# Mixture-of-experts block on one core: order of GpSimd's two indirect transfers in the expert loop

**Profile.** The page is one execution under the profiler, slowest core; times in us unless marked ns, Lnnn a source line. Parts: engine busy times, 40 slices in busy tenths (PEclk is TensorE's granted clock), DMA queues, the critical chain, the costliest instruction groups (busy, mean ns, idle before and its releaser), DMA issues.

```text
span 2063.1 us, 32251 instructions
## 1 busy us (share of the span) xinstructions
PE 1995.1 (97%) x7915; PEld 1190.9 (58%) x7916; DVE 1179.8 (57%) x1969; ACT 681.5 (33%) x1144; POOL 390.6 (19%) x478
## 2 busy tenths in 40 slices
PE   6999999999999999999989999999999999999998
PEld 3444446774444444454456666666666666666665
DVE  3117799884540111256356677866666676678764
ACT  4002215550022000121034444643444454445442
POOL 4000002120000000012012333323233333233232
PEclk9999999999999999999999999999999999999999
DMA  7111002000103001314147788987777787789972
GB/s 220 41 41 41 1 30 67 0 0 12 49 31 122 31 31 39 120 51 184 58 147 248 250 271 296 363 267 231 240 237 241 231 303 251 250 282 342 325 257 37
DMA packets 82332, 321.85 MB, mean 156 GB/s; under 512 B 15088, under 2 KB 31600, under 8 KB 57200
## 3 DMA queue, kind: packets, MB, share of 16 engines
q1 hardware_dynamic: 52272, 243.76, 30.9%
q0 software_dynamic: 27712, 69.13, 14.6%
q10 hardware_dynamic: 2304, 8.39, 1.0%
HBM read 294.21 MB, written 56.62 MB: 170 GB/s over the span
## 4 chain that ended last, share of the span: by engine, by line
PE 91%; DMA 3%; issue 2%; DVE 2%; ACT 1%; SPq 0%; ACTq 0%; DVEq 0%
PE ps L388 23%; PE ps L894 16%; PE ps L405 15%; PE ps L923 5%; PE ps L826 5%; PE ps L800 5%; PE ps L375 4%; PE ps L912 3%; PE ps L329 3%; PE ps L346 3%; PE ps L812 3%; DMA main<-w_up 2%; PE ps L986 1%; PE ps L339 1%; PE ps L395 1%
## 5 line engine op out<-in xcount | busy, mean ns | idle before, releaser
L405 PE MATMUL ps<-main,bias_t 128*128 x736 | 335.6, 599 | 13.4 <-issue 13.1
L894 PE MATMUL ps<-main,wring 128*128 128x512 f32 x768 | 330.4, 592 | 0.6 <-DVE main L527 0.6
L388 PE MATMUL ps<-w_hi,x_hi 128*128 (+1 forms) x752 | 303.6, 404 | 9.7 <-issue 8.3
L433 DVE TENSOR_TENSOR w_lo<-main,w_hi (+1 forms) x256 | 296.0, 1217 | 8.0 <-ACT w_hi L427 8.0
L388 PE MATMUL ps<-w_hi,x_lo 128*128 (+1 forms) x752 | 294.9, 392 | 0.0
L388 PE MATMUL ps<-w_lo,x_hi 128*128 (+1 forms) x752 | 294.2, 391 | 0.0
L427 ACT ACTIVATE w_hi<-main (+1 forms) x256 | 256.7, 1059 | 18.7 <-SPq L269 18.1
L894 PEld LDWEIGHTS ps<-main,wring 128*128 128x128 f32 x768 | 145.8, 190 | 184.0 <-issue 183.2
L765 POOL DMA_INDIRECT out<-wring,bias_t x92 | 158.0, 1717 | 395.1 <-DVE wring L1400 260.2
L405 PEld LDWEIGHTS ps<-main,bias_t 128*128 128x128 f32 x736 | 132.4, 190 | 155.7 <-issue 155.6
L590 DVE TENSOR_TENSOR x_lo<-ps,x_hi 128x512 fp32r<-128x512 f32 x188 | 121.0, 685 | 79.8 <-ACT x_hi L456 79.7
(11 more groups left out here) (172 smaller groups left out, 2263.6 us busy)
## 6 DMA issues: line engine op xcount, KB each, us to landing
main<-w_gate SPq DMA_DIRECT2D x64, 1024.0 KB, 5.2
main<-w_up SPq DMA_DIRECT2D x64, 1024.0 KB, 8.1
main<-w_down SPq DMA_DIRECT2D x64, 1024.0 KB, 9.9
wring<-w_in SPq DMA_DIRECT2D x12, 1024.0 KB, 5.3
main<-x SPq DMA_DIRECT2D x16, 512.0 KB, 6.5
wring<-w_in SPq DMA_DIRECT2D x3, 2048.0 KB, 7.9
main<-w_o SPq DMA_DIRECT2D x1, 4096.0 KB, 15.6
h_rows<-hr_t ACTq DMA_DIRECT2D x8, 512.0 KB, 2.8
```

The lines of the kernel that those rows point to most:

```text
L388: mm = pe.matmul(ps[2 + par][:, :], xp[:, cols], gu_cols(wp, e, k), start=(k == 0 and i == 0), stop=(k == KD - 1 and i == 2))
L405: mm = pe.matmul(ps[4 + n][:, :], hsT2[par][:, P * k:P * k + P], dn_cols(e, k, n), start=(k == 0), stop=(k == KF - 1))
L433: dve.tensor_tensor(w_lo[:, bass.ds((e % 2) * GU + j * PIECE, PIECE)], raw_gu[:, bass.ds((e % NGU) * GU + j * PIECE, PIECE)], w_hi[:, bass ...
L894: mm = pe.matmul(ps[2 * (it % 2) + b][:, :], gchunk(slot, part, m)[:, k, :], src[:, k, 512 * n:512 * n + 512], start=(k == 0), stop=(k == ...
```

**Timings so far.**

| | us |
|---|---|
| median of 3 runs | 2059.6 (2056.6 to 2060.45) |
| the profiled execution's own time | 2064.98 |
| its span | 2063.1 |
| TensorE matmul busy | 1995.1 (97%) |
| VectorE busy | 1179.8 (57%) |
| ScalarE busy | 681.5 (33%) |
| GpSimd busy | 390.6 (19%) |
| scatter-adds, 92 of them, GpSimd busy | 158.0 |
| mean granted TensorE clock | 0.994 |

**Computes.**

```python
    def expert_block(args):
        tok, w, e = args
        xb = h_pad[tok]
        y = (jax.nn.silu(xb @ w_gate[e]) * (xb @ w_up[e])) @ w_down[e]
        return y * w[:, None].astype(y.dtype)

    yb = lax.map(expert_block, (slot_tok.reshape(n_blocks, DISPATCH_BLOCK),
                                slot_w.reshape(n_blocks, DISPATCH_BLOCK), block_expert))
    routed = jax.ops.segment_sum(yb.reshape(n_slots, d), slot_tok, num_segments=n + 1)[:n]
```

**Change tried.** GpSimd's body for block b did: copy the token numbers of block b aside; issue the gather of block b+4; wait for y of block b and for the scatter-add of b-1; issue the scatter-add of block b. Now the gather of block b+4 stands behind the scatter-add of block b. The waits inside `gather` move with it, and the copy of the next body comes behind it.

```diff
@@ -752,7 +752,6 @@
                 named, returns = to_i[:, u % 2:u % 2 + 1], pool.to_reg(b + 1)
 
                 pool.tensor_copy(named, idx_i[:, u:u + 1]).then_inc(s["to_ready"], 1)
-                gather(pool, b + 4, u, last_token)
 
                 copied, before = pool.to_reg(b + 2), pool.to_reg(16 * b)
                 pool.wait_ge(s["acc_first"], 16 * NT // 2)
@@ -765,6 +764,7 @@
                 pool.indirect_dma_start(out, bass.IndirectOffsetOnAxis(ap=named, axis=0),
                                         y_sb[u % 2], None, bounds_check=last_token, oob_is_err=False, compute_op=ALU.add
                                         ).then_inc(s["y_out"], 16)
+                gather(pool, b + 4, u, last_token)
 
             all_blocks(pool, nblk, body)
             pool.wait_ge(s["y_out"], ((nblk + 3) // 4) * 64)
```

**Effect.** The edit hardly moved the run time (+0.25%).

The change made the kernel slower by a quarter of a per cent: median 2066.1 us (2063.2 to 2070.1, 12 runs) against 2060.98 us of before (12 runs beside it), ratio 1.0025, interval 1.0016 to 1.0035. One of the 12 runs of before took 3463.23 us; it is left out of the ratio and moves that median by 0.15 us. The profiled execution took 2066.26 us, span 2064.4 us, a typical one.

The account below looks back on a forecast made before the run. TensorE was taken to set the time in the expert loop, about 10.8 us a block, with nothing removed. About 1 us for one or two late blocks gave 2059.6 + 1 = 2060.6 us, range 2051 to 2074.

Parts of the forecast that it names:

- the sum: Whole kernel: 0 on the path for most blocks, about 1 us for one or two late ones, 2059.6 + 1 = 2060.6 us.
- The step that the gather's rows land 4.5 us before they are wanted: Gather of block b+4: rows there at 1623, wanted about 1627.5; even the slowest landing, 11.1 us, leaves about 1.5 us.
- The strongest way to the other side: Late scatter-add or busy queue holds gather 3 us more; ten blocks wait about 2 us, 2080 us; slower by over 0.2%: 0.33.
- the rest of TensorE's idle time: Expert loop, TensorE busy 952.84 of 980 us: the rest, mostly late weights and issue time, is untouched by GpSimd's order.
- The step that the scatter-add does not start earlier: GpSimd's scatter-add of block b: VectorE's copy of y releases it in both orders, so it starts no earlier.
- The step that VectorE will wait some tens of microseconds more for the copy of the indices: VectorE's wait for GpSimd's index copy: 19.3 us grows by a few tens of microseconds, nearly all absorbed.
- The step that GpSimd waits less for the last scatter-add: GpSimd's 62.7 us wait for the scatter-add may shorten, as one clear of the gather may land sooner; off the path.

**Why the prediction was right, and where its steps missed.**

The prediction was 2060.6 us, within 2051 to 2074, with "within 0.2%" as the likeliest (0.48) and "slower by over 0.2%" as the second (0.33). The measured 2066.1 us lies in the range, but in the second case: 0.25%, or 5.1 us, over before, where 1 us was forecast. That it lies so near is partly luck: the change moved three terms of 6 us each, which the sum did not have, and one of them has the other sign.

**The main cause.** In the two stages with a new expert in nearly every block (the dense stages), the gather behind the scatter-add lands too late for TensorE's transposes. Over 90 blocks of the loop, against the trace of before that lies nearer to that kernel's median (span 2058.4 us): transposes that wait for the gather +5.8 us (seven blocks); gaps between the transposes and the down product +6.0 us (57 blocks instead of 45); waits ahead of the gate and up products −6.5 us. That is +5.3 us, and the medians differ by 5.1 us. Of the gaps, 4.2 us stand in the same seven blocks: TensorE's load of the expert number for the down product comes behind the transposes in its program, and starts only when their wait is over. So the late gather costs 10.0 us, and 1.8 us more come from blocks that did not wait.

These other gaps are the same load, slow: with the change it takes over 0.6 us in 49 of their 50 blocks. It takes 0.30 us undisturbed; in the two traces of before it takes 0.68 to 1.32 us in all 89 blocks with a gap. It is slow only where it starts 2 to 4.5 us after a scatter-add.

Three changes of the kernel bear this out. With half of the weight bytes the two orders are 1.6 us apart (2064.85 and 2066.41 us), and no transpose waits. With the gather still behind y, but issued ahead of the scatter-add and of its wait for the last one, no transpose waits and the kernel takes 2047.82 us. With TensorE's load of the expert number moved ahead of the slot products, the gaps are gone and the change is no longer slower: 2040.22 us against 2043.59 us for the order of before, with overlapping intervals. There the transposes wait 9.4 us for the gather, and the order of before waits 15.1 us ahead of gate and up. So without the additional gaps, the late gather is paid for by the weight waits that vanish.

**The step that the gather's rows land 4.5 us before they are wanted, about 1.5 us with the slowest landing.** Right in the ordinary stages, where no transpose waits. Wrong where the loads are dense. The step took the landing from all blocks, and the start from one ordinary block. In the dense stages a scatter-add takes about 10 us to land, each waits for the last, and the gather stands behind it: it starts up to 5.9 us after VectorE's copy of y began, instead of 3.6 us, and lands in up to 12.3 us. The chain of the kernel after, in the second dense stage (start, us, what):

```profile
1901.45 10.94 DMA out<-wring,bias_t
...
1913.35 10.20 DMA out<-wring,bias_t
...
1924.52 10.85 DMA out<-wring,bias_t
```

and TensorE there, with the wait for the rows and then a gap:

```profile
1926.59 0.35 PE L365 MATMUL ps<-slot_tab,bias_t 128*128 x8
1927.43 1.09 PE L375 MATMUL ps<-cst,wring 128*128 128x128 f32 x8 [0.48 <-DMA wring<-h_rows,bias_t]
1928.79 1.55 PE L405 MATMUL ps<-main,bias_t 128*128 x3 [0.27 <-issue]
```

Seven transposes wait, 5.8 us in all, where the sum had 1 us. The strongest way to the other side named just this, ten blocks at 2 us, 20 us in all; it came at 0.8 us a block, and 1.4 us with the gap behind it. What it did not name are the weight waits that went.

**The step that failed: the rest of TensorE's idle time, "mostly late weights and issue time", is nothing that the order on GpSimd touches.** Both parts moved: the waits ahead of gate and up fell from 6.5 or 11.1 us to nothing, and the gaps, which the profile calls "issue", grew by 6 us. An idle time with no releaser in the profile is not therefore a constant of the kernel: with TensorE's instructions unchanged, the blocks with a gap went from 45 to 0 when the gather was put behind y but ahead of the scatter-add, and the kernel from 2062.26 to 2047.82 us.

**The step that the scatter-add does not start earlier.** Right in the ordinary stages (1.5 us after VectorE's copy of y begins, in both orders). In the dense stages it had been up to 7.2 us after it, and was at most 3.7 us with the change. This is the link to the 1.8 us: there is no gap of 0.1 us or more where the scatter-add starts less than 2.6 us ahead of TensorE's slot products (0 of 43 such blocks in the two traces of before), and the change leaves 5 such blocks of the 83 that did not wait, instead of 20 or more.

**The step that VectorE will wait some tens of microseconds more for the copy of the indices.** The other way: 19.3 us fell to 5.2 us. The copy behind the gather takes 0.19 to 0.27 us, where it mostly took 0.73 to 1.40, and in the dense stages it no longer stands behind a scatter-add that is 7 us late. This fits the end of the weight waits, since VectorE's split of the weights comes behind that wait and the next loads behind the split. No run took this link alone.

**The step that GpSimd waits less for the last scatter-add, off the path.** Its wait rose from 62.7 to 109.0 us, and it was on the path: each scatter-add now holds back the gather behind it.

**What stays open.** The records show when a load of a register is slow, not why: of TensorE's loads in the two traces of before, 110 of 177 that start 2 to 4.5 us after a scatter-add take over 0.45 us and none of 367 others, and at other ages 6 of 295 loads of all engines that met queue 0 over 60% busy are slow. The Trainium skill's page "DMA: Bandwidth & Descriptors", section "Latency and other measured facts", gives about 600 ns as the floor of a `tensor_load`. The trace does not agree: TensorE's loads here go down to 0.30 us, which is also their usual time, and the measurement decides. Open too is what ended the waits ahead of gate and up; and the terms of the sum are those of single executions, of which the two of before differ by 3.9 us.

**What to carry to other kernels.**

Before putting one transfer behind another on an engine that waits for landings, follow the chain in the stage with the densest traffic: the second inherits every delay of the first, and medians over the loop (6.4 us to landing for the scatter-add) hide a stage where it takes 10 us. Move register loads of the busiest engine to where a long run of work covers them, and away from a scatter-add that is a few microseconds old: here a load moved ahead of sixteen short products was worth 19 us in 2062, more than either order of the transfers. And treat "issue" as something that a change elsewhere can move; count it by stage in both traces, and look up how long the loads in it took.

**What was not expected of the hardware.**

A load of one number into a register of TensorE takes 0.30 us, and over 0.6 us, up to 1.3, in 78 of the 118 cases in two traces of before in which it starts 3 to 4 us after a scatter-add. With half of the weight bytes (143 MB instead of 244 MB on queue 1) the kernel was slower, 2064.85 against 2060.77 us: in the dense stages of before the scatter-adds start 2.7 to 3.8 us after VectorE's copy of y began (medians of two traces), with half of the bytes 1.5 us after it. More of TensorE's loads then start at the age at which they are slow, and 65 blocks instead of 45 have the gap. Five fills of unused buffers, 1.7 us of GpSimd's idle time in every block, made the kernel faster, 2054.18 against 2062.14 us; the scatter-adds start later there too, and 5 blocks have a gap. And with the gather behind y but ahead of the scatter-add TensorE waits 19.1 us ahead of gate and up, more than before, and the kernel is still 14 us faster, as no block has a gap.
